# Gate and up weights of an expert in four 1 MB transfers by halves of the K chunks, waited for by halves

## The edit

The gate and up weights of an expert come in four transfers instead of two: K chunks 0 to 3 of gate, the same of up, then chunks 4 to 7 of gate and of up. Each half has a semaphore. The first block of an expert waits for the first half before its first four chunks, and for the second half before its last four. The size of the contiguous pieces in HBM, the buffers and the order of the matmuls stay.

```diff
-        wgu_in = [sem(f"wgu_in{c}") for c in range(SETS)]
+        wgu_in = [[sem(f"wgu_in{c}_{q}") for q in range(NT)] for c in range(SETS)]
...
             def weights_gu(c, e):
-                for j, w in enumerate((w_e_gate, w_e_up)):
-                    sp.dma_start(w_gu[c][:, j].rearrange("p (q t) n -> p q t n", q=NT),
-                                 w[0, ORDER[e]:ORDER[e] + 1].rearrange("o (q p t) n -> p (o q) t n", q=NT, p=P)).then_inc(wgu_in[c], 16)
+                for q in range(NT):
+                    for j, w in enumerate((w_e_gate, w_e_up)):
+                        sp.dma_start(w_gu[c][:, j, q * NX:(q + 1) * NX, :],
+                                     w[0, ORDER[e]].rearrange("(q p t) n -> q p t n", q=NT, p=P)[q]).then_inc(wgu_in[c][q], 16)
...
-            def token_block(b, c, before):
+            def token_block(b, c, before, loaded=None):
 
                 pe.wait_ge(xt_c, b + 1)
+                if loaded is not None:
+                    pe.wait_ge(wgu_in[c][0], loaded)
                 if before is None:
-                    gate_up(c, range(KT)).then_inc(gu_ps, 1)
+                    gate_up(c, range(KT // 2))
+                    pe.wait_ge(wgu_in[c][1], loaded)
+                    gate_up(c, range(KT // 2, KT)).then_inc(gu_ps, 1)
                     rows_turned(b + 1)
                     return
                 pe.wait_ge(gu_free, b)
                 gate_up(c, range(KT // 2))
                 hidden_turned(b - 1)
+                if loaded is not None:
+                    pe.wait_ge(wgu_in[c][1], loaded)
                 gate_up(c, range(KT // 2, KT)).then_inc(gu_ps, 1)
                 rows_turned(b + 1)
                 down(b - 1, *before)
...
-                pe.wait_ge(wgu_in[c], 32 * i + 32)
-                token_block(first, c, before)
+                token_block(first, c, before, 32 * i + 32)
```

## The program it belongs to

```python
def expert_block(args):
    e, toks = args
    xb = xt[toks]
    hid = jax.nn.silu(xb @ w_e_gate[e]) * (xb @ w_e_up[e])
    return hid @ w_e_down[e]
...
contrib = (y_buf.reshape(P, D) * w_buf[:, None]).astype(xt.dtype)
y = jnp.zeros_like(xt).at[tok_buf].add(contrib)
```

## Baseline

| | us |
|---|---|
| median of 3 runs | 1874.75 |
| lowest, highest | 1870.53, 1879.89 |
| profiled execution, its own time | 1872.36 |
| its span | 1870.0 |
| TensorE matmul busy | 1672.3 (89%) |
| L1207, gate and up matmuls, x1632 | 379.0 |
| L1225, down matmuls, x816 | 186.3 |
| TensorE clock granted, mean | 0.962 |

### One profiled run, no edit

One profiled execution on the slowest core, in us unless ns is written; L12 is line 12 of the kernel. 1 busy time (PEld: TensorE's weight loads), 2 busy tenths in 40 slices (PEclk: granted clock), 3 DMA queues, 4 the chain that ended last, 5 costly groups with the idle time before them and its releaser, 6 DMA issues.

```text
span 1870.0 us, 22711 instructions
## 1 busy us (share of the span) xinstructions
PE 1672.3 (89%) x7893; PEld 865.2 (46%) x7894; DVE 974.8 (52%) x1920; ACT 493.4 (26%) x976; POOL 193.3 (10%) x369
## 2 busy tenths in 40 slices
PE   1897879999999898999999999399999989999882
PEld 0663354655654555667667455233333333333331
DVE  6567767877878667455655433433333323333223
ACT  2115334544543657010010111011111111111112
POOL 0010000000000000000000000112222222222120
PEclk9898989999999999999999999599999999999996
DMA  8562101010000111111211812789999846999995
GB/s 281 187 218 86 57 23 30 28 46 12 1 1 1 57 29 40 34 34 34 67 34 45 329 68 94 283 316 398 394 321 397 308 135 218 398 401 363 401 398 205
DMA packets 111096, 316.62 MB, mean 169 GB/s; under 512 B 15080, under 2 KB 52968, under 8 KB 86448
## 3 DMA queue, kind: packets, MB, share of 16 engines
q1 hardware_dynamic: 99280, 287.88, 40.5%
q0 software_dynamic: 11744, 27.79, 6.1%
HBM read 289.14 MB, written 26.51 MB: 169 GB/s over the span
## 4 chain that ended last, share of the span: by engine, by line
PE 78%; DVE 9%; DMA 6%; ACT 4%; issue 2%; SPq 1%; DVEq 0%; POOLq 0%; ACTq 0%; POOL 0%
PE ps L1207 18%; PE ps L1147 9%; PE ps L1225 9%; PE ps L1136 6%; PE ps L1161 6%; PE ps L1008 5%; PE ps L1033 4%; PE ps L1058 4%; DMA arena<-in_w_e_up_dram 3%; PE ps L1014 3%; PE ps L1084 3%; PE ps L962 3%; PE ps L1044 2%; ACT arena L792 2%; DVE arena L1392 2%
## 5 line engine op out<-in xcount | busy, mean ns | idle before, releaser
L1207 PE MATMUL ps<-arena 128*64 128x512 f32 x1632 | 379.0, 607 | 18.7 <-DMA arena<-in_w_e_up_dram 10.9
L1736 DVE COPY arena<-ps 128x256 f32<-128x256 f32 x51 | 21.7, 425 | 396.1 <-ACT arena L893 396.1
L1207 PEld LDWEIGHTS ps<-arena 128*64 128x64 f32 x1632 | 115.7, 139 | 235.4 <-issue 228.2
L1225 PE MATMUL ps<-arena 128*64 128x512 f32 x816 | 186.3, 598 | 0.5 <-ACT arena L897 0.5
L1147 PE MATMUL ps<-rounded 128*128 128x512 f32 x768 | 183.3, 398 | 0.0
L1410 DVE TENSOR_SCALAR_CACHE_REDUCE arena<-arena,small 128x384 bf16<-128x384 f32 (+2 forms) x204 | 181.5, 940 | 0.0
L1147 PEld LDWEIGHTS ps<-rounded 128*128 128x128 f32 x768 | 144.2, 188 | 36.6 <-issue 7.6
L695 POOL DMA_INDIRECT sum_rows<-arena,ones x51 | 81.4, 1595 | 439.3 <-DVE arena L1758 420.1
L1008 PE MATMUL ps<-arena 128*128 128x512 f32 x256 | 116.8, 610 | 4.8 <-ACT arena L758 3.4
L1473 DVE CUSTOM_DVE_ANT_0 arena<-ps,arena 128x896 f32<-128x896 f32 (+7 forms) x128 | 91.7, 754 | 53.5 <-PE ps L1033 53.2
L1058 PE MATMUL ps<-arena 128*64 128x128 f32 x1152 | 96.4, 286 | 23.3 <-ACT arena L792 21.8
(11 more groups left out here) (265 smaller groups left out, 1906.8 us busy)
## 6 DMA issues: line engine op xcount, KB each, us to landing
arena<-in_w_e_gate_dram SPq DMA_DIRECT2D x32, 2048.0 KB, 15.0
arena<-in_w_e_up_dram SPq DMA_DIRECT2D x32, 2048.0 KB, 20.7
arena<-in_w_e_down_dram SPq DMA_DIRECT2D x32, 2048.0 KB, 15.7
arena<-in_w_mod_dram SPq DMA_DIRECT2D x12, 2048.0 KB, 8.6
arena<-in_w_in_dram SPq DMA_DIRECT2D x33, 512.0 KB, 4.3
arena<-in_x_dram SPq DMA_DIRECT2D x16, 512.0 KB, 12.4
sum_rows<-arena SPq DMA_DIRECT2D x9, 512.0 KB, 2.6
arena<-cum_rows SPq DMA_DIRECT2D x8, 512.0 KB, 5.1
```

Source lines behind the costliest of these rows:

```text
L1207: m = pe.matmul(ps[o * TB:(o + 1) * TB, 2, 0:2 * FQ].rearrange("p (j n) -> p j n", j=2), xT[:, k % NX, k // NX * TB:(k // NX + 1) * TB], w ...
L1225: m = pe.matmul(ps[o * TB:(o + 1) * TB, 5, 0:DQ], hidT[:, k % NH_T, k // NH_T * TB:(k // NH_T + 1) * TB], w_dn[c][:, k, o * DQ:(o + 1) * D ...
```

## Expected

The tail's end was taken to hang on the DMA engines, at about 400 GB/s. The last block's 5.2 to 6.2 us, with earlier stalls mostly adding nothing, gave about 5.7 us off 1874.75, or 1869 us, range 1861 to 1877.

## Measured

The kernel needs nearly the same time, 0.42% less.

The kernel takes 1866.38 us (median of 16 runs, 1863.87 to 1871.48) against 1875.38 us before (16 runs, 1869.78 to 1879.99). The ratio is 0.9958, 95% interval 0.9947 to 0.9969: 7.9 us less, with 5.8 to 9.9 us inside the interval. The profiled execution took 1866.81 us, with a span of 1864.5 us (before: 1872.36 and 1870.0).

The account below looks back on a forecast made before the run.

Parts of the forecast that it names:

- A premise: Expert loop: most experts have more than one block of about 11.7 us, so weights mostly come before they are wanted.
- the last step: Last expert's block: first half starts at about 1813.1, second at 1818.4 to 1819.4 instead of 1824.66, 5.2 to 6.2 us earlier.
- The earlier stalls: Waits at 1749 and 1766: their 3.50 and 2.20 us, and 2.7 us for slow matmuls, mostly not gained on top.
- The rival: Full tail queue: two more transfers per expert take back 5 us, time ends near 1880 us; no separate chance given.

Follow-up runs that it names:

- before, again: The kernel before with no edit, profiled a second time: 1871.61 us in one run, span 1869.4 us.

## Looking back

### Why the prediction was right, and what it was unsure of

**Main cause.** The gain comes from the last of the 32 experts alone: its block now runs its first four K chunks while the second 2 MB of its weights are still in flight. With only that expert waiting by halves the kernel took 1866.23 us, as the changed kernel does (1866.38). With all experts but that one waiting by halves it took 1872.23 us, and with every expert waiting for all of its weights, but the four transfers kept, 1872.0; both are level with the kernel before (1873.95 in the same series; ratios 1.0002 and 0.9993, whose intervals hold 1). So the split wait at one expert is worth 5.6 to 6.0 us by the medians, and 5.8 to 8.2 us by the differences of the ratios.

**Where the time is bound.** The prediction said that the end hangs on the DMA engines, which run without a pause in the tail. That holds. In the four traces where the last expert waits for all of its weights, its block starts within 0.7 us of the same time, though TensorE is there up to 6.6 us earlier in one than in another (its arrival is the start of the block less its bracketed wait; all in us of the span):

| kernel | TensorE arrives | first half starts | second half starts | span |
|---|---|---|---|---|
| before | 1813.19 | 1818.38 | 1824.66 | 1870.0 |
| before, again | 1815.56 | 1817.86 | 1823.58 | 1869.4 |
| four transfers, one wait for all | 1812.28 | 1817.69 | 1824.05 | 1869.6 |
| split wait at all experts but the last | 1808.98 | 1818.41 | 1824.45 | 1869.8 |
| the change | 1809.21 | 1812.75 | 1818.42 | 1864.5 |
| split wait at the last expert only | 1814.96 | 1814.96 | 1818.94 | 1864.2 |

In the first four rows arrival differs by 6.6 us and the span by 0.6. Nor does the landing follow the time at which the buffers came free: the first gate issue for the last expert was at 1785.53, 1787.90, 1784.62 and 1781.31 (in the order of the rows), and its last up weights landed at 1818.15, 1817.63, 1817.41 and 1818.17.

**A premise that was wrong.** The prediction said that most experts have more than one block, so that weights mostly come early. The profiled execution had 51 blocks for 32 experts, and by the spacing of the gate issues (one per expert, 11.7 us per block, an estimate) 21 experts have one block and 11 have more, one of them seven. The 6 MB of an expert take about 15.7 us at 400 GB/s (an estimate), more than the 11.7 us of one block, so only the longer experts between them let the transfers catch up: from 1500 to 1550 us, with the expert of seven blocks and the one behind it, the DMA share before was 0.42. In the tail, where one-block experts follow each other, the transfers fall behind, as the prediction said, and its sum rests on the tail alone.

**The size of the last step.** The prediction had the second half of the last expert's block start 5.2 to 6.2 us earlier. Measured: the first half starts at 1812.75 and the second at 1818.42, 6.24 us earlier, at the upper edge. (It let a first half of 5.91 us from 1813.1 end before 1819; that sum is 1819.0, which changes nothing in its range.) The second half now starts where the first half started before, at 1818.38. So the gain is the time that the first half and its transposes took there, with the part of it that ran at the lower clock: the first half took 5.91 us in that trace and 5.35 to 5.99 us in the other three that wait for all of the last expert's weights, where full clock gives 3.65. With the change the first half took 5.21 us, and the slow part costs next to nothing, as forecast: it ended at 1817.96. With the split wait at all experts but the last, where the last issue was within 0.2 us of the same time, the second half of the weights landed at 1818.17.

**The earlier stalls.** They were said to be mostly not gained on top. They are not gained at all. With the split wait at all experts but the last the stall near 1749 went, the next ended 5.9 us sooner after 3.23 us of waiting, and TensorE then stood 9.43 us at the last expert, for a time level with the kernel before. With the split wait at the last expert only, the two early stalls were 7.98 us, and the time was that of the full change.

**The rival.** It was that two more transfers per expert would cost queue time, some 5 us in the tail at an assumed 0.5 us each. SyncE's issues of gate and up weights are indeed held more often: from 1720 to 1800 us eleven of 1 MB took over 1 us each, where two of 2 MB did before. Two rows of SyncE's timeline with the change:

```profile
1748.02 4.89 SPq L542 DMA_DIRECT2D arena<-in_w_e_gate_dram  x1
...
1759.46 4.98 SPq L542 DMA_DIRECT2D arena<-in_w_e_gate_dram  x1
```

But the held issues cost nothing here. With four transfers and one wait for all of them the stretch from 1740 to 1760 us reads:

```profile
1740.00:1760.00 20.00, 16.79 (x66) 5.71 (x64) 4.41 (x9) 2.63 (x6) 3.01 (x4) 0.83 1.03 396
```

It moved 396 GB/s, against 394 before, and the time was level (ratio 0.9993). An issue that isn't held takes 0.33 to 0.43 us of SyncE, near the 0.5 us that were assumed, but it did not move the landing of the last weights (1817.41 here, 1818.15 before). The Trainium skill, "DMA: Bandwidth & Descriptors", section "Bandwidth", lists 341 GB/s for a 1 MB transfer and 425 for 16 MB, issued from GpSimd. By that, 1 MB pieces would be slower; the windows here, issued from SyncE and queued without a pause, show 394 GB/s from 1740 to 1760 us in both kernels, so for such a queue the measurement decides.

**The total.** Forecast was 5.7 us off, 1869 us; by medians it is 9.0, by the ratio 7.9 (5.8 to 9.9). So the direction and the place were right and the size was short. The timeline bears out 6.24 us at the last block, and the rest, 1.7 us by the ratio and 2.8 by the medians, is in neither profile. The four transfers may hold some of it, but one run has them at a ratio of 0.9993 (0.9985 to 1.0002) and another, with the split wait at all experts but the last, at 1.0002, so that isn't shown. Another candidate is the clock. In the 23 executions of the kernel before that ran beside the experiments, the five with a mean granted clock of 0.962 took 1872.2 us on average and the six with 0.959 or less 1876.0. Both profiled executions of that kernel had 0.962 or more, above its median of 0.960, so they ran at a higher clock than is usual for it; the changed kernel was profiled at 0.964, near its median of 0.963. Whether the change takes more slow matmuls off the path in other executions was not seen, and the remainder stays open.

### What to carry to other kernels

Where a queue of transfers never runs dry up to the end, look first at the last transfer that is waited for. What can be computed on its first part while the rest comes is worth its full length, and stalls ahead of it were worth nothing here: splitting all waits but the last brought 0 us, and splitting the last one alone about 6. That holds as long as the engine still comes to the last block in time. With the last wait alone split it came there 2.2 us after the time at which the full change starts the block (1814.96, 1812.75), and its second half started only 0.5 us later. Splitting 2 MB transfers into 1 MB ones cost nothing while the queue stayed full (ratio 0.9993). The Trainium skill, "DMA: Bandwidth & Descriptors", section "Rules for kernel authors", has the general form, to issue the DMA early, compute, and wait on its semaphore late, there to overlap the fixed setup cost. The traces agree that the late wait pays, with 6.24 us for a wait moved half a block later; what it overlapped here is the transfer of the second 2 MB.

### What the runs showed of the hardware

- The granted clock falls behind similar waits in one execution and not in another. Sixteen matmuls took 3.65 us behind 3.12 and 3.26 us of idling, 6.32 behind 3.50, 6.50 behind 3.21, and 5.35 behind only 2.30 us. The windows from 1740 to 1760 us show 0.83 of full speed where the block was slow (part of it at 1.2 GHz) and 1.00 where it was not. Such a slow stretch here costs nothing as long as the weights of a later expert end the wait.
- SyncE's issues of 1 MB transfers were held up to 4.98 us in the full stretch, where a free one takes 0.33 to 0.43 us. The GB/s from 1740 to 1820 us stayed at 394 to 409. In the second profile of the kernel before, an issue of 2 MB was held 7.48 us.
- The same wait for the same weights is named after the up weights in one trace and "issue" in another. Its place in the code and where it ends tell more than its name.
